# Moving a tile's turned copy and block differences into its own VectorE iteration, and its transposes one k step earlier

**Profiler page.** How to read it: one execution, slowest core, us unless ns; L and a number is a source line. 1 busy time by engine, 2 the same in 40 slices (tenths; PEclk the granted TensorE clock), 3 DMA queues, 4 the chain that set the end, 5 groups by cost and what they waited for, 6 DMA issues and landing times. The chain is left out here.

```text
span 2432.3 us, 28695 instructions
## 1 busy us (share of the span) xinstructions
PE 2310.1 (95%) x10892; PEld 1757.0 (72%) x10892; DVE 1758.5 (72%) x1965; ACT 1141.5 (47%) x1413; POOL 400.7 (16%) x276
## 2 busy tenths in 40 slices
PE   7999999959999999996999999999979999998998
PEld 6776566836666666664878886677868888887887
DVE  5552586368999998886874545745589999887877
ACT  4221123227777777676534436712354444433434
POOL 3110100011322223221030001200123323310000
PEclk8999999969999999998999999999989999999999
DMA  5112033369999999996423324052212322217684
GB/s 170 48 46 70 18 122 136 141 237 336 378 371 371 365 366 372 364 346 220 141 96 113 130 78 148 1 176 102 82 49 87 95 79 87 90 49 247 229 294 156
DMA packets 212722, 426.00 MB, mean 175 GB/s; under 512 B 19479, under 2 KB 124951, under 8 KB 196201
## 3 DMA queue, kind: packets, MB, share of 16 engines
q1 hardware_dynamic: 203368, 407.35, 47.1%
q0 software_dynamic: 9216, 16.81, 3.0%
HBM read 373.48 MB, written 59.76 MB: 178 GB/s over the span
## 5 line engine op out<-in xcount | busy, mean ns | idle before, releaser
L143 PE MATMUL up_ps<-blocks_high,up_operand_high 128*128 128x512 f32 x616 | 240.7, 391 | 3.9 <-PEq L3274 3.9
L145 PE MATMUL up_ps<-blocks_high,up_operand_rest 128*128 128x512 f32 x616 | 240.4, 390 | 0.0
L1524 DVE TENSOR_TENSOR expert_rest<-expert_early_raw,expert_high 128x2048 fp32r<-128x2048 f32 x75 | 170.4, 2289 | 22.1 <-ACT expert_high L1518 21.4
L1961 POOL DMA_INDIRECT mixed_residual<-y_rows,row_ids x32 | 112.3, 3510 | 419.9 <-DVE y_rows L1904 419.9
L1518 ACT ACTIVATE expert_high<-expert_early_raw 128x2048 fp32r<-128x2048 f32 x75 | 143.3, 1913 | 25.7 <-DMA expert_early_raw<-in_w_up_dram 9.8
L1524 DVE TENSOR_TENSOR expert_rest<-expert_raw,expert_high 128x2048 fp32r<-128x2048 f32 x60 | 136.3, 2290 | 20.5 <-ACT expert_high L1518 20.2
L1524 DVE TENSOR_TENSOR expert_rest<-res,expert_high 128x2048 fp32r<-128x2048 f32 x57 | 129.8, 2291 | 21.2 <-ACT expert_high L1518 20.9
L3743 DVE TENSOR_TENSOR up_operand_rest<-res,up_operand_high 128x512 fp32r<-128x512 f32 x152 | 141.2, 940 | 3.4 <-ACT up_operand_high L3699 3.4
L2768 DVE TENSOR_TENSOR second_op_rest<-res,second_op_high 128x512 fp32r<-128x512 f32 x98 | 74.3, 762 | 93.5 <-ACT second_op_high L2605 93.5
L144 PE MATMUL up_ps<-plain_blocks_rest,up_operand_high 128*128 128x512 f32 x352 | 137.9, 392 | 0.0
L143 PEld LDWEIGHTS up_ps<-blocks_high,up_operand_high 128*128 128x128 f32 x616 | 116.2, 189 | 28.5 <-DVE up_operand_rest L3398 4.2
(11 more groups left out here) (497 smaller groups left out, 6097.0 us busy)
## 6 DMA issues: line engine op xcount, KB each, us to landing
expert_early_raw<-in_w_gate_dram SPq DMA_DIRECT2D x27, 1024.0 KB, 25.4
expert_early_raw<-in_w_up_dram SPq DMA_DIRECT2D x24, 1024.0 KB, 23.6
expert_early_raw<-in_w_down_dram SPq DMA_DIRECT2D x24, 1024.0 KB, 26.6
expert_raw<-in_w_down_dram SPq DMA_DIRECT2D x22, 1024.0 KB, 24.8
res<-in_w_up_dram SPq DMA_DIRECT2D x88, 256.0 KB, 4.0
expert_raw<-in_w_up_dram SPq DMA_DIRECT2D x21, 1024.0 KB, 23.8
res<-in_w_gate_dram SPq DMA_DIRECT2D x20, 1024.0 KB, 25.8
res<-gated_products SPq DMA_DIRECT2D x77, 256.0 KB, 3.1
```

The costliest lines, as they stand in the source:

```text
L143: nc.tensor.matmul(out, w_high, x_high, start=start, stop=False, skip_group_check=goes_on)
L145: return nc.tensor.matmul(out, w_rest, x_high, start=False, stop=stop, skip_group_check=goes_on)
L1524: self.nc.vector.tensor_tensor(self.rest_part[:, s, :], self.raw[n % RAW_SLOTS], self.high_part[:, s, :].bitcast(F32), ALU.subtract).then_ ...
L1961: pool.indirect_dma_start(m.mixed_dram, bass.IndirectOffsetOnAxis(ap=ids, axis=0), y[:, s, :], None, bounds_check=SEQ - 1, oob_is_err=Fals ...
```

**Old kernel.**

| | us |
|---|---|
| median of 3 runs | 2434.15 (2433.5 to 2434.4) |
| the profiled execution's own time | 2434.05 |
| its span in the trace | 2432.3 |
| TensorE (PE) busy | 2310.1 (95%) |
| VectorE (DVE) busy | 1758.5 (72%) |
| ScalarE (ACT) busy | 1141.5 (47%) |
| GpSimd (POOL) busy | 400.7 (16%) |

**Computes.**

```python
mix = (g_a * y_a + g_b * y_b) @ w_o[l]
x = x + rms_norm(mix, norm_mix_post[l])
f = conv_gated_ffn(rms_norm(x, norm_ffn_pre[l]), w_up[l], conv_w[l], conv_b[l], w_down[l])
# conv_gated_ffn starts with hu = x @ w_up
```

**Change tried.** In each iteration VectorE now waits for the tile's own transposes and copies them out at once, where before it copied the previous tile's. The block differences T1 and T3 of a pair follow the copy of its second tile; T2 and T4 stand in the next iteration between the two norms. The last tile's norms are no longer preceded by copies and strips. The first block's strips are cut into 3 + 1 tiles (before 2 + 1 + 1), the second block's into 3 + 1 (before 2 + 2), both of them in `ffn_up`, so that `STRIPS` is 4. TensorE's transposes stand ahead of k step 5 of the next tile's product; before, ahead of k step 6.

```diff
@@ -249,7 +249,7 @@
                 pe.wait_ge(self.w_rest, k + 1)
                 if k == KT - 1:
                     pe.wait_ge(self.x_rest, 2)
-            if k == KT - 2 and between is not None:
+            if k == KT - 3 and between is not None:
                 between()
             for half in range(2):
                 cols = slice(half * BANK, (half + 1) * BANK)
@@ -3411,27 +3411,24 @@
             for t in range(TT):
                 if t + 2 < TT:
                     wide.tile_rest(dve, t + 2)
-                if t < TT - 1:
-                    norm.vector_part(nc, dve, m, t, ps[:, t % 2, :, :], res_in=res_tile_in[t])
-                    normed(t)
+                norm.vector_part(nc, dve, m, t, ps[:, t % 2, :, :], res_in=res_tile_in[t])
+                if t > TT // 2:
+                    mix(t - 1 - TT // 2, (B.T2,))
+                if TT // 2 < t < TT - 1:
+                    mix(t - 1 - TT // 2, (B.T4,))
                 if t == TT - 1:
-                    blocks.strip_rest(dve, B.B11, range(0, 2), mixed=8)
-                if t:
-                    turn_out(t - 1)
-                if TT // 2 < t < TT - 1:
-                    mix(t - 1 - TT // 2, (B.T1, B.T3, B.T2, B.T4))
-            blocks.strip_rest(dve, B.B21, range(0, 2), mixed=8)
-            mix(2, (B.T1,))
-            blocks.strip_rest(dve, B.B11, range(2, 3), mixed=9)
-            norm.vector_part(nc, dve, m, TT - 1, ps[:, (TT - 1) % 2, :, :], res_in=res_tile_in[TT - 1])
-            mix(2, (B.T3,))
-            operand_rest(0)
-            normed(TT - 1)
-            mix(2, (B.T2, B.T4))
-            turn_out(TT - 1)
+                    operand_rest(0)
+                normed(t)
+                if t == TT - 1:
+                    mix(t - 1 - TT // 2, (B.T4,))
+                    operand_rest(1)
+                turn_out(t)
+                if TT // 2 <= t < TT - 1:
+                    mix(t - TT // 2, (B.T1, B.T3))
+                if t == TT - 2:
+                    blocks.strip_rest(dve, B.B11, range(0, 3), mixed=9)
             mix(3, (B.T1,))
             blocks.strip_rest(dve, B.B11, range(3, 4), mixed=13)
-            operand_rest(1)
 
 
 class TokenBlocks:
@@ -3445,7 +3442,7 @@
     ORDER = B11, B21, T2, T1, T3, T4, B22 = range(7)
     HIGH_AT = {B11: 3, B21: 2, T2: 5, T1: 6, T3: 4, T4: 0, B22: 1}
     OPERANDS = 10
-    STRIPS = 5
+    STRIPS = 4
     MIXED_AT = {T1: 4 * (TT // 2 - 1) + 1, T3: 4 * (TT // 2 - 1) + 2, T2: 4 * (TT // 2 - 1) + 3, T4: 4 * (TT // 2)}
 
     def __init__(self, nc, m, mem):
@@ -3763,8 +3760,9 @@
                 nc.vector.tensor_tensor(value[:, f % 2, :], value[:, f % 2, :], gate[:], ALU.mult).then_inc(prod, 1)
 
             B = TokenBlocks
+            blocks.strip_rest(dve, B.B21, range(0, 3), mixed=B.MIXED_AT[B.T1])
             blocks.mix(dve, TT // 2 - 1, (B.T3, B.T2, B.T4))
-            blocks.strip_rest(dve, B.B21, range(2, 4), mixed=B.MIXED_AT[B.T4])
+            blocks.strip_rest(dve, B.B21, range(3, 4), mixed=B.MIXED_AT[B.T4])
             for n in range(DONE, AHEAD):
                 rest_of(n)
                 if n < len(TokenBlocks.ORDER):
```

**Predicted.** TensorE was taken to set the end, its matmuls back to back in the second mixer's output product. 1.36 + 5 x 1.25 = about +7.5 us, tail -2.0, together +5.5: 2439.7 us (slower by 0.23%), range 2436.0 to 2442.0.

**Outcome.** About level: a run takes 0.3% more time than it did.

| | before | after |
|---|---|---|
| median, us (9 runs each, same chip) | 2433.5 (2431.08 to 2437.59) | 2441.21 (2437.23 to 2445.02) |
| ratio after/before, 95% interval | | 1.003 [1.0022, 1.0039] |
| span of the profiled execution, us | 2432.3 | 2440.5 |
| TensorE / VectorE / ScalarE busy, us | 2310.1 / 1758.5 / 1141.5 | 2315.0 / 1756.6 / 1141.4 |
| mean granted TensorE clock | 0.974 | 0.972 |

What follows compares the result with a forecast made beforehand.

Steps and rivals of the forecast that it cites:

- both opposing parts: Second mixer's output product: transposes one k step earlier cost about +7.5 us; the tail behind the last tile gives -2.0 us.
- tile 1: Second mixer's output product: tile 1, which waits already, ends a whole k step of 1.36 us later.
- tile 7: Last tile of the second mixer's output product: its chain is shorter, so it stays about level.
- Steady tiles: Output product tiles 2 to 6: transposes asked for six matmuls (1.36 us) earlier must wait about 1.25 us each.
- the tail: Behind the last tile, to the first up product: norm wait -3.2, operand rest -0.6, second block's strip +1.8; sum -2.0 us.
- the later operands of the up product: Up product after the stage boundary: its later operands had slack and keep it; no size given.
- The forecast's way to the other side: Last transposes and first up product: shorter idle restores full clock, returning some 3.5 us; 2436.2 us, inside 0.2% (range's chance 0.37).

**Why the prediction was right, and where a term was too small.**

The prediction was slower by 5.5 us (2439.7); measured were 7.7 us by the medians (2433.5 to 2441.21). Direction, cause and both opposing parts held; one term, tile 1, was mis-sized, and tile 7 came out level partly for a reason that the forecast did not name.

The main cause of the measured outcome: the transposes were asked for one k step earlier than the normed rows can be there. Moving that one step back in the changed kernel returned 9.7 us between the end of tile 0's product and the first up matmul (107.22 to 97.53 us), and moving it forward in the old kernel alone cost 8.1 us there and left the whole time 0.3% longer.

- Steady tiles: the forecast said that the normed rows are just in time for transposes at k step 6 and that nothing in their chain gets shorter, so that at step 5 each of tiles 2 to 6 waits about 1.25 us. Measured: 1.30 us each. With ScalarE's 1.06 us operand copy moved behind the first norm, VectorE's rest of it behind the normed rows, and step 5 kept, a steady tile took 12.1 us instead of 13.1 and the whole time was that of the old kernel (2434.32 against 2433.97 us): it is the chain that is waited for.
- Tile 7 was forecast level, because its chain is shorter: it came out 0.22 us shorter (12.08 us against 12.30). For the rows it transposes no operand of a later tile has to be made, so they come about 1 us sooner. Two effects met: with VectorE's new order and the old step tile 7 took 11.78 us, so the order gave 0.52 us and the earlier step took 0.30. The order's share was not in the forecast; in the old kernel the same rows had stood behind block differences on VectorE.
- Tile 1 was forecast to end one step, 1.36 us, later. It ended 2.83 us later: this is the term that was mis-sized. It waits already in the old kernel, and the forecast added the step at full clock. But TensorE's idle stretch ahead of its transposes grew from 1.03 to 2.39 us, and the granted clock then stood at half. The forecast had asked what the clock would do only in the tail, not here, where the idle stretch grew. The busy times of two stretches of 2 us, from the transposes on: PE, PEld, DVE, ACT, POOL, then the granted clock. Before:

```profile
1693.30:1695.30 2.00, 1.92 (x13) 1.75 (x14) 0.02 (x1) 0.00 (x0) 0.00 (x0) 1.00 0.15 61
1695.30:1697.30 2.00, 2.00 (x11) 1.64 (x10) 0.00 (x0) 0.00 (x0) 0.00 (x0) 1.00 0.00 0
```

After:

```profile
1694.40:1696.40 2.00, 1.97 (x9) 1.97 (x10) 0.00 (x0) 0.00 (x0) 0.00 (x0) 0.50 0.22 88
1696.40:1698.40 2.00, 2.00 (x7) 1.59 (x7) 1.22 (x1) 0.00 (x0) 0.00 (x0) 0.71 0.00 0
```

The transposes and the sixth matmul behind them, timeline of TensorE before:

```profile
1693.38 1.09 PE L3334 MATMUL branches_ps<-ident,norm_scaled 128*128 128x128 f32 x8 [1.03 <-DVE norm_scaled L3386]
...
1695.47 0.39 PE L145 MATMUL branches_ps<-w_o_w_high,w_o_x_rest 128*128 128x512 f32 x1
```

After the change the transposes and the matmuls behind them, of which the row at 1697.98 is the sixth:

```profile
1694.43 1.97 PE L3334 MATMUL branches_ps<-ident,norm_scaled 128*128 128x128 f32 x8 [2.39 <-DVE norm_scaled L3386]
1696.05 0.78 PE L143 MATMUL branches_ps<-w_o_w_high,w_o_x_high 128*128 128x512 f32 x1
1696.62 0.63 PE L144 MATMUL branches_ps<-w_o_w_rest,w_o_x_high 128*128 128x512 f32 x1
1697.05 0.63 PE L145 MATMUL branches_ps<-w_o_w_high,w_o_x_rest 128*128 128x512 f32 x1
...
1697.98 0.39 PE L145 MATMUL branches_ps<-w_o_w_high,w_o_x_rest 128*128 128x512 f32 x1
1698.21 0.40 PE L143 MATMUL branches_ps<-w_o_w_high,w_o_x_high 128*128 128x512 f32 x1
```

Matmuls 0.43 us apart, then 0.23: from the first transpose to the sixth matmul behind it 3.55 us, where the old kernel took 2.09. That is 1.46 us, and 1.36 + 1.46 = 2.82 is what tile 1 lost. With the shorter chain the idle stretch was 1.39 us, the clock stayed at full, and tile 1 took 13.39 us. With the old order and step 5, where the idle stretch was 2.39 us again, the clock fell again and tile 1 took 16.00 us. That the clock makes the 1.46 us rests on these rows; no run changed the clock alone.

- The tail was forecast at -2.0 us: VectorE takes up the last tile's norm 3.2 us sooner, an operand rest of 0.6 us moves into a wait, and a second strip of 1.8 us stands ahead of the first up product. It was measured at -2.0 (15.88 to 13.88 us from the last square to the first up matmul). The wait ahead of the last tile's reciprocal went from 3.32 to 0.10 us; with the extra strip taken from the first up product's wait, that product started 1.69 us earlier. The forecast that the later operands of the up product have slack held: from its first matmul to the end both kernels take 647.9 us.
- The forecast's way to the other side, that a shorter idle stretch brings the last transposes and the first up product back to full clock, did not come: the idle stretch fell from 10.09 to 6.87 us, but the transposes took 1.97 us in both kernels, at a granted clock of 0.50, and the first 3 us of the up product ran at 0.50 in both.

Sum: 2.83 + 5 x 1.30 - 0.22 - 2.00 = +7.1 us against the +5.5 forecast. Of the missing 1.6 us, 1.46 is tile 1's clock. The remaining distance to the measured 7.7 us is inside the interval.

**What to carry to other kernels.**

Before an instruction that waits is moved forward on the engine that sets the end, look at how far ahead of it the data come: here the normed rows were 0.05 us ahead of the weight load of the transposes, and moving the transposes by six matmuls turned almost all of that move into waiting, once in each of five tiles. Two edits that ship together should be timed apart: VectorE's new order with the old step gained 2.6 us from the end of tile 0's product to the first up matmul, and the step cost 9.7 us there. Where a wait of about 1 us is lengthened, price the clock too: 1.4 us more idle time cost 2.8 here.

**What the runs showed of the hardware.**

- TensorE's granted clock fell to half (1.2 of 2.4 GHz) behind an idle stretch of 2.39 us in a product that had been dense, in all three kernels that had that stretch (the change, the old order with step 5, and the change with the first up product waiting for its own strips alone); it stayed at full behind stretches of 1.03, 1.08 and 1.39 us, even when 1.08 came back every 13 us. It did not always fall before the work resumed: in the change the transposes began at half clock, in the two others the fall came some 0.4 and 0.6 us after they had begun. Between 1.39 and 2.39 us the traces show both. Ahead of an expert product (y_ps, L143), in code that the change does not touch, TensorE idled for 1.97 us in both kernels: in the trace before the clock was 1.00 over the 2 us from 1111.78, in the trace after 0.54 over the 2 us from 1113.74. So the runs do not show at which length it falls.
- VectorE's block differences slowed while GpSimd formed weight sums. Timeline after the change, VectorE and GpSimd:

```profile
1763.74 1.04 DVE L3520 TENSOR_TENSOR mixed_blocks<-mixT 128x512 f32<-128x512 f32 x1
1764.19 1.74 POOL L3323 TENSOR_TENSOR res<-res 128x512 f32<-128x512 f32 x1
1764.70 1.77 DVE L3522 TENSOR_TENSOR mixed_blocks<-mixT 128x512 f32<-128x512 f32 x1
```

The same difference takes 0.69 us alone (one tile pair earlier, at 1751.27). The Trainium skill says in GPSIMD Engine Reference, section Specifications, that GpSimd shares its SBUF interfaces with VectorE and contends with VectorE instructions that have two SBUF inputs. The trace agrees: a difference with both inputs in SBUF took 1.77 us beside GpSimd's sums and 0.69 us without them; no run took the sums away. In the old kernel such slowed differences stood ahead of the reciprocal of tile 6's first norm, which started at 1759.36, 1.70 us behind the end of its root at 1757.66. In the changed order they lie where VectorE has time: tile 6's reciprocal follows its root by 0.10 us (1768.14, root end 1768.04). That fits the 0.52 us by which VectorE's new order with the old step shortened tile 7; how much of it is the slowing by GpSimd and how much the place of the differences, no run shows.
